# Weight splits handed over at another point, first weight pieces taken early, the embedding woven into the residual's last update, and the softmax's division placed one job later

### What is the reference?

```python
def first_block(...):                     # 256 tokens, width 2048
    proj = rmsnorm(x, norm_attn) @ w_in   # 12 dilated, 8 blocked, 12 sparse heads of 64
    x = x + concat([o_a, o_b, o_c]) @ w_out
    x = x + conv_ffn(rmsnorm(x, norm_mlp), w_up, conv_w, conv_b, w_down)   # 2048 -> 2*5632 -> 2048
    return rmsnorm(x, norm_final)

def second_block(h, p, ...):
    n = rms_norm(h, attn_norm)
    c_q, c_kv, k_r, x_r, y_r, ga, gr = split_columns(n @ w_in_2)
    y_attn = mla_branch(...)              # 16 heads, softmax over 256 keys
    y_rnn = rglru_branch(...)
    h = h + (sigmoid(ga) * y_attn + sigmoid(gr) * y_rnn) @ w_out_2
    h = h + peer_ffn(rms_norm(h, ffn_norm), ...)     # 16384 experts, dense here
    gate = sigmoid(rms_norm(h, ple_norm) @ w_ple_gate)
    h = h + gate * (p @ w_ple_proj)       # p: 256 x 256
    return rms_norm(h, final_norm)
```

### What was edited?

With `pace` 1 (the feed-forward part, and everything from the end of the latent attention on) a piece that is done first frees its pair, then the next piece's high half is placed, and its low half is placed one piece later than its high half, at the latest where the piece is taken. With `pace` 0 the order is the old one. `early` steps, which were in the list and did nothing, now place loads and splits of the first four pieces among the loads and norm steps of x. Merging the experts' sum into x, the norm's sums and the embedding are interleaved, the fence between them is gone, and the embedding uses old buffers. The division of the softmax (`shares`) comes on VectorE after the next job's scores. One attention stage goes from lag 1 to lag 2. An unused GpSimd branch is dropped.

```diff
@@ -487,7 +487,7 @@
     def weave(jobs, front, back, fillers, lag=2):
         todo = [list(f) + [0, None][len(f) - 2:] for f in fillers]
         rounds = len(jobs) + lag + 1
-        now = [None]
+        now, behind = [None], []
 
         def advance(n, most, due):
             while most > 0 and (todo or now[0]):
@@ -508,10 +508,14 @@
                 back(jobs[n - lag - 1])
             if lag <= n < len(jobs) + lag:
                 transposed(jobs[n - lag])
+            if 0 < n <= len(jobs):
+                behind.append(jobs[n - 1])
             if n < len(jobs):
                 while any(f[3] is not None and f[3] <= n for f in todo + [now[0]] * (now[0] is not None)):
                     advance(n, 1, True)
                 front(jobs[n])
+            while behind:
+                step("shares", behind.pop(0))
             left = sum(f[1] for f in todo) + (now[0][1] if now[0] else 0)
             advance(n, -(-left // (rounds - n)), False)
         while todo or now[0]:
@@ -580,7 +584,7 @@
         todo.append((to_k(D["w_in"], 22 + j, j, room), 2))
         if j % 2:
             todo.append((to_v(3 + j // 2, 128 * (j - 1), room), 4))
-    weave(jobs, front, back, todo, 1)
+    weave(jobs, front, back, todo, 2)
 
     step("mark", "h_read")
     h_free = [("P", "h_read"), ("V", "h_read")]
@@ -616,6 +620,7 @@
     prepare(N2, 15, xt[15])
     h2 = scale(N2)["keys"]
     fence()
+    step("pace", 1)
     st.close()
 
 
@@ -681,6 +686,7 @@
     down(*before, N4)
     prepare(N4, 15, xt[15])
     n4 = scale(N4)["keys"]
+    step("pace", 0)
     step("fence", "block2")
     st.close()
 
@@ -1030,36 +1037,29 @@
                 step("summed", i, cb, bank[4 * i + cb].ap, turn(), p - 1 + half)
                 bank[4 * i + cb].free = [("sum", i, cb)]
     N6 = prenorm("ple_norm_2", XT, 16, H, [("P", "u_done")])
-    for c in range(16):
-        s = PT.next()
-        step("merge", c, s.ap, list(s.free), xt[c])
-        xt[c] = ("merge", c)
-        s.free = [xt[c]]
-        if c:
-            prepare(N6, c - 1, xt[c - 1])
-    prepare(N6, 15, xt[15])
-    n6 = scale(N6)["keys"]
-    fence()
-    st.close()
-
-
-
-    st = ExitStack()
-    al = allocator(st)
-    emb = tiles(al(16 * S))
-    GB = Ring([Slot(al(S)) for _ in range(3)])
-    fin = tiles(al(16 * S))
+    emb, fin = tiles(work[:, 0:4096]), tiles(acc.rearrange("p i c -> p (i c)"))
+    GB = CB
     for c in range(4):
         p = piece(D["w_ple_proj"][c])
         step("take", p)
         for j in range(4):
             s = PP.next()
-            step("embed", c, j, p, s.ap, list(s.free))
+            step("embed", c, j, p, s.ap, list(s.free), [("gm", 127)])
             s.free = [("emb", 4 * c + j)]
         step("give", p)
-        tick()
-    flush()
-    N7 = prenorm("final_norm_2", XT, 16, None)
+        for k in range(4 * c, 4 * c + 4):
+            s = PT.next()
+            step("merge", k, s.ap, list(s.free), xt[k])
+            xt[k] = ("merge", k)
+            s.free = [xt[k]]
+            if k:
+                prepare(N6, k - 1, xt[k - 1])
+    prepare(N6, 15, xt[15])
+    n6 = scale(N6)["keys"]
+
+
+
+    N7 = prenorm("final_norm_2", XT, 16, None, [("tr", 15)])
     N7["dst"] = fin
     for n in range(16):
         g = GB.next()
@@ -1088,45 +1088,69 @@
         raw_free, spl_free = [None] * NRAW, [None] * NSPL
         n = {"load": 0, "split": 0, "cut": 0, "take": 0}
 
+        held, most = [], 0
+
+        def lows(left, need=-1):
+            while held and (len(held) > left or held[0] <= need):
+                p = pieces[held[0]]
+                raw_free[p["raw"]], raw_busy[p["raw"]] = ("lo", held[0]), False
+                made.append(("lo", held.pop(0)))
+
+        def load():
+            a, p = n["load"] % NRAW, pieces[n["load"]]
+            p["raw"], p["raw_free"] = a, raw_free[a]
+            raw_busy[a] = True
+            made.append(("load", n["load"]))
+            n["load"] += 1
+
+        def split():
+            b, p = n["cut"] % NSPL, pieces[n["split"]]
+            n["cut"] += 1
+            p["spl"], p["spl_free"] = b, spl_free[b]
+            spl_busy[b] = True
+            made.append(("hi", n["split"]))
+            held.append(n["split"])
+            n["split"] += 1
+            lows(most)
+
         def pump():
             moved = True
             while moved:
                 moved = False
-                if n["load"] < len(pieces):
-                    a = n["load"] % NRAW
-                    if not raw_busy[a]:
-                        p = pieces[n["load"]]
-                        p["raw"], p["raw_free"] = a, raw_free[a]
-                        raw_busy[a] = True
-                        made.append(("load", n["load"]))
-                        n["load"] += 1
-                        moved = True
+                if n["load"] < len(pieces) and not raw_busy[n["load"] % NRAW]:
+                    load()
+                    moved = True
                 if n["split"] < n["load"]:
-                    p = pieces[n["split"]]
-                    if not p["cut"]:
+                    if not pieces[n["split"]]["cut"]:
                         n["split"] += 1
                         moved = True
                     elif not spl_busy[n["cut"] % NSPL]:
-                        b = n["cut"] % NSPL
-                        n["cut"] += 1
-                        p["spl"], p["spl_free"] = b, spl_free[b]
-                        spl_busy[b] = True
-                        made.append(("split", n["split"]))
-                        raw_free[p["raw"]], raw_busy[p["raw"]] = ("lo", n["split"]), False
-                        n["split"] += 1
+                        split()
                         moved = True
+
         for s in steps:
             if s[0] == "take":
                 if n["split"] <= n["take"]:
                     pump()
                 n["take"] += 1
+                lows(most, s[1])
+            elif s[0] == "early":
+                while n["load"] <= s[1]:
+                    load()
+                while n["split"] <= s[2]:
+                    split()
             elif s[0] == "give":
-                pump()
+                if not most:
+                    pump()
                 p = pieces[s[1]]
                 if p["cut"]:
                     spl_free[p["spl"]], spl_busy[p["spl"]] = ("used", s[1]), False
                 else:
                     raw_free[p["raw"]], raw_busy[p["raw"]] = ("used", s[1]), False
+                if most:
+                    pump()
+            elif s[0] == "pace":
+                most = s[1]
             else:
                 made.append(s)
         return made
@@ -1382,7 +1406,7 @@
                                    rhs=sk[:, m * 128:(m + 1) * 128], start=True, stop=True)
                 ins.then_inc(*P.up(("score", n)))
             elif k == "embed":
-                _, c, j, p, ap, before = s
+                _, c, j, p, ap, before, kept = s
                 a = spl_ap[pieces[p]["spl"]]
                 q.wait_ge(*done(("lo", p)))
                 for x in before:
@@ -1494,7 +1518,7 @@
 
         for s in steps:
             k = s[0]
-            if k == "split":
+            if k == "hi":
                 p = pieces[s[1]]
                 if p["cut"]:
                     q.wait_ge(*done(("land", s[1])))
@@ -1632,8 +1656,10 @@
                 q.wait_ge(*done(("gx", n)))
                 e.activation(g, g, ACT.Exp, accum_out=hsm[:, 0:1]).then_inc(*A.up(("ge", n)))
             elif k == "embed":
-                _, c, j, p, ap, before = s
+                _, c, j, p, ap, before, kept = s
                 q.wait_ge(*done(("used", p) if j == 3 else ("emb_mm", 4 * c + j)))
+                for x in kept:
+                    q.wait_ge(*done(x))
                 e.activation(emb[:, 4 * c + j, :], ap[:, 0:S], ACT.Copy).then_inc(*A.up(("emb", 4 * c + j)))
             mark_here(A, "A", s)
             if k == "fence":
@@ -1772,7 +1798,7 @@
         e.tensor_tensor(gfa[:, :], vcol("norm_final", 0, 16), vcol("attn_norm_2", 0, 16), ALU.mult).then_inc(*V.up(("gfa",)))
         for s in steps:
             k = s[0]
-            if k == "split":
+            if k == "lo":
                 p = pieces[s[1]]
                 if p["cut"] == 1:
                     h, l = spl_ap[p["spl"]]
@@ -1935,12 +1961,16 @@
                 q.wait_ge(*V.now())
                 if len(parts) == 1:
                     e.tensor_scalar(c[:, 3:4], c[:, 0:1], -scale, None, ALU.mult).then_inc(*V.up(("mx", id_)))
-                    q.wait_ge(*done(("e", id_, 0)))
-                    e.reciprocal(c[:, 7:8], c[:, 4:5]).then_inc(*V.up())
                 else:
                     e.tensor_reduce(c[:, 3:4], c[:, 0:len(parts)], AX, ALU.max, negate=True
                                     ).then_inc(*V.up(("mx", id_)))
-                    q.wait_ge(*done(("e", id_, len(parts) - 1)))
+            elif k == "shares":
+                job = s[1]
```

(13 more changed lines are left out.)

### What does the profiler show before the change?

One profiled execution on the slowest core, in us unless ns is written; L12 is line 12 of the kernel. 1 busy time (PEld: TensorE's weight loads), 2 busy tenths in 40 slices (PEclk: granted clock), 3 DMA queues, 4 the chain that ended last, 5 costly groups with the idle time before them and its releaser, 6 DMA issues.

```text
span 4109.4 us, 67003 instructions
## 1 busy us (share of the span) xinstructions
PE 3919.6 (95%) x28202; PEld 3656.7 (89%) x28202; DVE 2530.1 (62%) x4344; ACT 1877.7 (46%) x2731; POOL 610.8 (15%) x474
## 2 busy tenths in 40 slices
PE   7999999999999988988999999999999999999998
PEld 6886889999999988887999999999999888888878
DVE  4454466666666677777555567777554455555555
ACT  4333345444444545555444444555444344444454
POOL 1000001000000210000000028888700000000011
PEclk9997999999999999999999999999999999999999
DMA  5432346666665554343656668888876677777744
GB/s 172 161 119 77 92 129 200 204 210 197 206 199 169 160 157 139 122 134 118 188 185 185 186 185 192 205 201 206 219 225 203 198 233 239 229 238 231 237 146 139
DMA packets 266349, 743.47 MB, mean 181 GB/s; under 512 B 60413, under 2 KB 87453, under 8 KB 265918
## 3 DMA queue, kind: packets, MB, share of 16 engines
q1 hardware_dynamic: 215358, 688.69, 53.9%
q0 software_dynamic: 50688, 50.49, 5.9%
HBM read 703.23 MB, written 35.83 MB: 180 GB/s over the span
## 4 chain that ended last, share of the span: by engine, by line
PE 76%; DVE 14%; ACT 6%; issue 2%; POOL 1%; DMA 1%; SPq 0%; DVEq 0%; ACTq 0%; POOLq 0%
PE ps L1223 52%; PE ps L1407 17%; DVE spl L1780 6%; ACT sph L1502 4%; PE ps L1232 2%; DVE t L1791 2%; PE ps L1332 1%; PE ps L1360 1%; DVE t L1702 1%; DVE t L2013 1%; PE ps L1342 1%; POOL total L2133 1%; DVE t L1973 0%; ACT t L1581 0%; DVE t L1932 0%
## 5 line engine op out<-in xcount | busy, mean ns | idle before, releaser
L1223 PE MATMUL ps<-hcat,sph 128*128 128x256 f32 x11840 | 2179.9, 286 | 68.2 <-DVE spl L1780 40.6
L1780 DVE TENSOR_TENSOR spl<-raw,sph 128x1024 fp32r<-128x1024 f32 (+2 forms) x1292 | 1543.5, 1196 | 993.3 <-ACT sph L1502 992.0
L1223 PEld LDWEIGHTS ps<-hcat,sph 128*128 128x128 f32 x11840 | 1867.3, 194 | 94.5 <-DVE spl L1780 48.8
L1223 PE MATMUL ps<-hcat,spl 128*128 128x256 f32 x5920 | 1686.1, 285 | 0.0
L1502 ACT ACTIVATE sph<-raw 128x1024 fp32r<-128x1024 f32 (+2 forms) x1292 | 1315.5, 1026 | 783.9 <-PE ps L1223 536.2
L1223 PEld LDWEIGHTS ps<-hcat,spl 128*128 128x128 f32 x5920 | 1147.7, 194 | 0.0
L1223 PE MATMUL ps<-t,sph 128*128 128x256 f32 x3488 | 633.4, 284 | 32.1 <-DVE spl L1780 15.0
L1407 PE MATMUL ps<-sph,t 128*128 128x512 f32 x2048 | 646.1, 397 | 9.6 <-DVE t L2098 9.6
L1223 PEld LDWEIGHTS ps<-t,sph 128*128 128x128 f32 x3488 | 542.2, 191 | 39.8 <-DVE spl L1780 19.8
L1223 PE MATMUL ps<-t,spl 128*128 128x256 f32 x1744 | 493.3, 283 | 0.0
L1407 PEld LDWEIGHTS ps<-sph,t 128*128 128x128 f32 x2048 | 386.0, 188 | 103.3 <-DVE t L2098 9.8
(11 more groups left out here) (245 smaller groups left out, 2335.9 us busy)
## 6 DMA issues: line engine op xcount, KB each, us to landing
raw<-in_u_dense SPq DMA_DIRECT2D x256, 512.0 KB, 4.5
raw<-in_peer_v SPq DMA_DIRECT2D x256, 512.0 KB, 4.5
raw<-in_w_up SPq DMA_DIRECT2D x176, 512.0 KB, 4.4
raw<-in_w_down SPq DMA_DIRECT2D x80, 512.0 KB, 4.4
raw<-in_w_in SPq DMA_DIRECT2D x52, 512.0 KB, 4.4
gates_scratch<-t POOLq DMA_DIRECT2D x32, 512.0 KB, 3.0
raw<-in_w_xr SPq DMA_DIRECT2D x32, 512.0 KB, 3.9
raw<-in_w_yr SPq DMA_DIRECT2D x32, 512.0 KB, 3.8
```

Of the source, the lines that this page charges most:

```text
L1223: ins = e.matmul(o, lhsT=a[c][:, j * 128:(j + 1) * 128], rhs=L["x"][d][:, n, :], start=k0 + j + c + d == 0, stop=k0 + j == last and c == 1)
L1780: e.tensor_tensor(l[:, 0:p["n"]], raw_ap[p["raw"]][:, 0:p["n"]], h[:, 0:p["n"]].bitcast(fp32), ALU.subtract).then_inc(*V.up(("lo", s[1])))
```

### What were the times without the change?

| what | value |
|---|---|
| time, median of 3 runs | 4110.88 us (4106.86 to 4115.78) |
| the profiled execution's own time | 4111.25 us |
| its span | 4109.4 us |
| TensorE (PE) busy | 3919.6 us, 95% |
| VectorE (DVE) busy | 2530.1 us, 62% |
| ScalarE (ACT) busy | 1877.7 us, 46% |
| mean granted TensorE clock | 0.975 |
| matmuls in 700 to 800, 900 to 1000, 1300 to 1400 us (feed-forward) | 757, 817, 792 |
| matmuls in 1500 to 1600, 1700 to 1800 us (latent attention, recurrence) | 672, 682 |
| matmuls in each 100 us from 2000 to 2300 us (projections of block 2) | 844, 844, 843 |
| granted clock in 3965 to 4000 and in 4000 to 4110 us | 0.76 and 0.93 |

### Did it help?

Change in run time: -1.4%.

The changed kernel takes 4051.68 us, the median of 4 runs (4050.09 to 4057.85); the kernel before took 4109.77 us, the median of its 4 runs on record. The ratio is 0.986, with a 95% interval of 0.9842 to 0.9877: some 58 us less, the whole of it clear of the scatter. The execution that was profiled took 4053.2 us and has a span of 4051.4 us.

A forecast was written before the change was run, and what follows sets the result against it. The prediction took TensorE to bound the kernel, busy for 3919.6 of 4109.4 us. Terms of 30, 8, 12 and 10 us sum to 60 us: 4110.9 - 60 = 4051 us, range 4015 to 4082 us.

The forecast's parts named there:

- the largest term: Feed-forward part: letting the high half start when its pair comes free takes 30 us off.
- ScalarE's order as the cause: Feed-forward part: ScalarE's convolution step, before the next high half, waits 192.4 us for VectorE's evacuation, making both halves late.
- the prediction's list: Waits: ScalarE 192.4 us for VectorE's evacuation, TensorE 26.8 us for low halves, VectorE 60.8 us for ScalarE at softmax's reciprocal.
- The risk that was named: Dense expert stages: later low halves could cost 3% of some 1,500 us, giving about 4120 us; slower had chance 0.03.
- The division: Softmax's reciprocal: VectorE's 60.8 us wait for ScalarE goes, and TensorE gets back perhaps 10 us.
- The start: Start of kernel: early weight pieces let TensorE follow the arriving x, though x's last tiles come later; 8 us off.
- The end: Between experts' sums and gate: norm sums and embedding woven together take about 20 us; 12 us off.

### Why was the prediction right, and where its reason was wrong?

The forecast was 4051 us in a range of 4015 to 4082 us; 4051.68 us was measured. That the sum came out within 1 us is luck: the feed-forward part gave 9.6 us and the attention of block 1 some 6 us more than was put down, the start and the end 7 and 6 us less, and the latent attention took 6.6 us longer in this trace. The reason given for the largest term was wrong.

**Main cause: the distance between the halves.** What made the kernel faster is that each weight piece's low half is placed one piece behind its high half in VectorE's order. The kernel before with this alone took 4064.67 us, ratio 0.9896 (0.9879 to 0.9912), where the whole change has 0.986; its feed-forward part fell from 758.0 to 720.3 us, VectorE's wait for high halves from 700 to 1300 us went from 162.1 us to none, and TensorE's for low halves from 20.2 us to none. Most of the rest is the division of the softmax, below.

**The step that failed: ScalarE's order as the cause.** The prediction said that ScalarE's convolution step stands before the next high half and waits for VectorE's evacuation, that this makes the halves late, and that freeing the pair before placing the split cures it. With that order, the low half right behind the high half and all else of the change kept, the kernel took 4107.6 us, ratio 1.0006, and the feed-forward part 753.5 us: nearly nothing of the gain. With the old order and the low half one piece later, again with all else of the change, it took 4049.97 us, ratio 0.9857, and the convolution's wait from 700 to 1300 us was still 136.9 us, against 148.4 us in the kernel before. That wait was the largest figure in the prediction's list, but it cost nothing. What held TensorE was the low half, late because VectorE stood idle for its high half with other ready work behind it; TensorE waited in the lists where the two halves were placed together (18.5 to 20.2 us) and in none where they were a piece apart. With both the old order and the halves together, all else of the change kept, the kernel took 4094.3 us, ratio 0.9974.

A wait of VectorE alone is no loss either. In the changed kernel 96.8 us of its waits for high halves are left in this stretch, and TensorE runs 838 to 843 matmuls in each 100 us. There ScalarE waits 281.6 us for TensorE before its high halves, so VectorE probably waits only because it has run ahead of TensorE; that reading was not tested.

**The size of it.** 30 us were taken off the feed-forward part, and 39.6 us came. The prediction's list of waits had TensorE waiting only 26.8 us for low halves, and its count of matmuls (757 to 817 in 100 us against 844) put the loss near 50 us over 600 to 1400 us; in fact the windows of 100 us from 700 to 1400 us run up to 822. Over the part itself the count does better: 6018 matmuls at 844 in 100 us need 713 of the 758 us, an estimate of 45 us lost, of which 39.6 us were had.

**The risk that was named was the gain.** The prediction's strongest way to a slower time was that later low halves would starve the expert stages, at about 4120 us. It did not happen: from the gates to the last expert matmul the parts take 2019.8 us after and 2020.5 us before.

**The division.** 10 us were expected of placing it one job later, as time given back to TensorE from 60.8 us of VectorE's waits. With the division put back alone the kernel took 4068.23 us, 16.5 us more than 4051.68 us, and by the ratios (0.9907 against 0.986) some 19 us; VectorE waited 60.8 us again. The mechanism was right in direction, and its size was put too low. The gain lies in block 1. There the kernels with the division one job later took 443.7 to 452.4 us in attention and output projection, and those with it in its old place 459.1 to 461.7 us. From 350 to 370 us TensorE was also granted 0.50 of its clock, the lower level, with the division in its old place, and 0.84 in the changed kernel. In the latent attention, with 32 of the jobs, it gave nothing: 487.5 to 495.1 us with it later, 488.2 to 491.3 us in its old place. The 6.6 us that this part lost between the kernel before and the changed kernel is no cost of the division: another kernel with the same program in this part took 487.5 us. Why it gains nothing there stays open.

**The start.** 8 us were expected of taking the first four weight pieces early, and the first scores came 0.9 us earlier, which is within the scatter: with early pieces they came at 189.8 to 195.5 us in five kernels, without at 190.7 to 191.2 us in three. The first matmul did come at 11.31 instead of 26.02 us, but the second piece arrived late, TensorE ran starved and at the lower clock, and the third piece's split stood behind the squares, until 28.63 us. VectorE stood idle for 6.36 us before that piece's low half with a step behind it that TensorE needed, and TensorE waited 8.03 us. Without the early pieces the kernel took 4056.38 us, 0.9876 (0.9859 to 0.9892) to the changed kernel's 0.986 (0.9842 to 0.9877), which leaves open whether they are worth anything.

**The end.** 12 us were expected of weaving the embedding into the last merging, and 6.2 us came. The woven stage takes 28.1 us from the last expert matmul to the gate's first, where about 20 us were forecast and 33.3 us were before: ScalarE has the norm's copies (0.40 us each), squares (0.31 us), the embedding's evacuations (0.39 us) and high halves (0.95 us) in one row, and the chain runs through it. The three other kernels with the woven stage and the late low half took 133.5 to 137.1 us from the last expert matmul to the end, so the gain is there each time. It also leans on the distance between the halves: with the old order and the halves together the merging took 25.3 us instead of 15.7 us, and most of the gain at the end was gone (141.3 us from the last expert matmul to the end, against 143.4 us before and 137.2 us after). With the halves together and the new order it was 143.9 us.

### What carries over to other kernels?

When one engine makes a value and another engine uses it at the same point of a shared list of steps, put the use one step later than the making, so that the user never stands idle with other ready work behind it; what decides is whether TensorE waits for what comes late, not which wait in the list is the longest. Judge a stretch of small matmuls by how many ran in it against the densest stretch of the kernel. Starting an engine earlier is worth only what the rest of its supply can follow.

### What did the runs show of the hardware that was not expected?

The TensorE that shows 20.00 us of busy time in 20 us, with 60 matmuls in it (the kernel before, 350 to 370 us), was granted only 0.50 of its clock; at 81 matmuls in the same 20 us of the changed kernel it was 0.84. Busy time did not show it, the count and the granted clock did. Which of the two, few matmuls or the lower clock, brings the other is not separated here.

The same program for one stage differed by 7.6 us between kernels that were changed elsewhere (latent attention, 495.1 and 487.5 us). A difference of that size in one part of one pair of traces is no evidence by itself.
